# Triangular inverse on diagonal blocks of 64, with the last doubling for the corner alone, in a two-block transformer kernel

### Which function is being tuned?

```python
def step(state, inp):
    r_t, w_t, k_t, v_t, a_t, b_t = inp          # a = -kk, b = kk * a
    sa = jnp.einsum('bhvk,bhk->bhv', state, a_t)
    state = (state * w_t[:, :, None, :] + sa[..., None] * b_t[:, :, None, :]
             + v_t[..., None] * k_t[:, :, None, :])
    y_t = jnp.einsum('bhvk,bhk->bhv', state, r_t)
    return state, y_t
_, y = lax.scan(step, state0, xs)
```

```python
b = [0, 512, 1280, 1472, 1664, 1856, 2048, 2240, 2432, 2468]
a_, q, kc, vc, ksl, vsl, kw, vw, gl = [w[:, b[n]:b[n + 1]] for n in range(9)]
# u, v = gelu(a_); v = rmsnorm(v); gates = sigmoid(gl)
```

### What does the change do?

The matrices are held as their two diagonal blocks of 64 on partitions 0 to 63 and 64 to 127, each 64 columns wide (TN, TD, XD). Five levels run on these with matmuls of 64 rows, 64 columns and 64 moved elements, one for each diagonal block. The sixth computes only the lower-left corner of 64x64; the diagonal blocks are copied by ScalarE into the full TT, whose other corner is zeroed. The masks shrink to 64 columns. In the first block, the columns of the even projection are reordered so that the gated unit's come in the fourth group, its Gelu, square sum and square root move into the projection's side work, the gates' Sigmoid becomes Exp on ScalarE with an addition and a reciprocal on VectorE, and VectorE's side work gets a place ahead of each weight split as well as behind it (both mixers).

```diff
@@
     ("cm01", 30), ("cmadd", 30), ("inv", 8), ("gnot", 384), ("seg", 256),
-] + [(f"lv{m}", 128) for m in range(7)] + [(f"lt{m}", 128) for m in range(7)]
+] + [(f"lv{m}", 64) for m in range(6)] + [(f"lt{m}", 64) for m in range(6)] + [("id64", 64), ("free", 960)]
@@
                 dve_proj_tile(v, q, tag, 2 * g, Z)
+                next(side, None)
                 dve_split(v, q, *{0: (n0 + 5, n0 + 6), 1: (n0 + 7, n0 + 8), 2: (n0 + 9,)}.get(g, ()))
@@
                 q.own()
-                q.wait_ge(a_gate, 1)
                 v.tensor_tensor(cst[:, 1, a, :], cst[:, 1, a, :], gv[:, a, :, 0], ALU.mult).then_inc(*q.up(v_own))
@@
             copy_heads(act, q, eQT, 12, 3, [5, 6, 7], 0)
+            z_done(q, 0, 4)
+            act.activation(uv, eZ[:, :, 1536:2048], ACT.Gelu_apprx_tanh).then_inc(*q.up(a_uv))
+            q.wait_ge(v_ev, 3)
+            act.activation(ssq, ssq, ACT.Sqrt).then_inc(*q.up(a_uv))
             copy_heads(act, q, eKT[:, 0:4], 4, 6, [4], 0)
...
         def dve_even_early(v, q):
-            yield
-            yield
+            for _ in range(5):
+                yield
             copy_heads(v, q, QN, 12, 0, [4, 5, 6], 1)
...
             dve_rope(v, q, eZ, 0, 18, 64, 8, eTmp, v_ev)
+            yield
             yield
@@
+            q.wait_ge(a_uv, 1)
+            for a in range(2):
+                v.tensor_tensor_reduce(out=acc[:, a, :], in0=vS[:, a, :], in1=vS[:, a, :], scale=1.0, scalar=0.0,
+                                       op0=ALU.mult, op1=ALU.add, accum_out=ssq[:, a:a + 1]).then_inc(*q.up(v_own))
+            q.own()
+            v.tensor_scalar(ssq, ssq, 1.0 / 256, 1e-6, ALU.mult, ALU.add).then_inc(*q.up(v_ev))
+            yield
             yield
@@
             copy_heads(act, q, eKT[:, 8:12], 4, 8, [6], 0)
-            z_done(q, 0)
-            act.activation(uv, eZ[:, :, 1956:2468], ACT.Gelu_apprx_tanh).then_inc(*q.up(a_uv))
-            q.wait_ge(v_ev, 3)
-            act.activation(ssq, ssq, ACT.Sqrt).then_inc(*q.up(a_uv))
-            act.activation(gts, eZ[:, :, 1920:1956], ACT.Sigmoid).then_inc(*q.up(a_gate))
             for w in range(2):
...
                 act.activation(hidt[0:45, w, :], ps[0:45, 4 + w, 0:256], ACT.Gelu_apprx_tanh).then_inc(*q.up(a_hid))
+            z_done(q, 0)
+            act.activation(gts, eZ[:, :, 2432:2468], ACT.Exp, scale=-1.0).then_inc(*q.up(a_gate))
             act_attention(act, q, even_items, 0, 0, ePT, act_even_side(act, q))
...
-            q.wait_ge(a_uv, 1)
-            q.wait_ge(p_hT, 9)
-            for a in range(2):
-                q.own()
-                v.tensor_tensor_reduce(out=SQ[:, a, :], in0=vS[:, a, :], in1=vS[:, a, :], scale=1.0, scalar=0.0,
-                                       op0=ALU.mult, op1=ALU.add, accum_out=ssq[:, a:a + 1]).then_inc(*q.up(v_own))
-            q.own()
-            v.tensor_scalar(ssq, ssq, 1.0 / 256, 1e-6, ALU.mult, ALU.add).then_inc(*q.up(v_ev))
             q.wait_ge(a_uv, 2)
...
+            q.wait_ge(a_gate, 1)
+            v.tensor_scalar(gts, gts, 1.0, None, ALU.add).then_inc(*q.up(v_own))
+            q.own()
+            v.reciprocal(gts, gts).then_inc(*q.up(v_own))
@@
         def dve_odd_early(v, q, chosen_first):
+            yield
             z_done(q, 1, 1)
             dve_rope(v, q, oZ, 0, 5, 32, 4, oTmp, v_rope2)
+            yield
             yield
@@
                 v.tensor_tensor(w_, w_, KC("madd%d" % th), ALU.add).then_inc(*q.up(v_own))
+            yield
             z_done(q, 1, 3)
@@
         UT = lr.rearrange("p (c v) -> p c v", c=4)
-        TN = XG[:, 0:2048].rearrange("p (i t) -> p i t", i=16)
+        TN, TD = XG[:, 0:1024].rearrange("p (i t) -> p i t", i=16), XG[:, 1024:2048].rearrange("p (i t) -> p i t", i=16)
+        XD = XX[:, 0:1024].rearrange("p (i t) -> p i t", i=16)
         TT2 = [x.rearrange("p c t -> p (c t)").rearrange("p (i t) -> p i t", i=8) for x in (Rr, d4)]
         AV = AI.rearrange("p c t -> p (c t)").rearrange("p (i v) -> p i v", i=16)
-        WT = XX[:, 0:4, :]
-        YC = XX[:, 8:16, :].rearrange("p i t -> p (i t)").rearrange("p (j n) -> p j n", j=2)
-        YS = TN[:, 0:8, :].rearrange("p i t -> p (i t)").rearrange("p (j n) -> p j n", j=2)
+        WT = XX[:, 0:512].rearrange("p (c t) -> p c t", c=4)
+        YC = XX[:, 1024:2048].rearrange("p (j n) -> p j n", j=2)
+        YS = XG[:, 0:1024].rearrange("p (j n) -> p j n", j=2)
         Y = Rr
@@
+        HALVES = (slice(0, 64), slice(64, 128))
+        def masked(n, s):
+            return KC(n).bitcast(U32)[s].unsqueeze(1).broadcast_to([s.stop - s.start, 4, 64])
+        def four(b):
+            return ps[:, b, 0:256].rearrange("p (w t) -> p w t", w=4)
@@
                             a, b = GXt[r0:r0 + 64, c, j, 0, :], AI[r0:r0 + 64, c, 128 * j:128 * j + 128]
-                            m = pe.matmul(ps[:, 4 * way + i // 4, (i % 4) * 128:(i % 4) * 128 + 128], (a, b)[way], (b, a)[way], start=True, stop=True, skip_group_check=True)
+                            if way:
+                                m = pe.matmul(ps[:, 4 + i // 4, (i % 4) * 128:(i % 4) * 128 + 128], b, a, start=True, stop=True, skip_group_check=True)
+                            else:
+                                for d in HALVES:
+                                    m = pe.matmul(ps[d, i // 4, (i % 4) * 64:(i % 4) * 64 + 64], a[:, d], b[:, d], start=True, stop=True, skip_group_check=True)
                 m.then_inc(*q.up(p_gm))
@@
                     for w in range(4):
-                        i = 4 * s + w
-                        m = pe.matmul(ps[:, s, w * 128:(w + 1) * 128], GM[:, i, 0:128], TN[:, i, :], start=True, stop=True)
+                        i, o = 4 * s + w, slice(w * 64, w * 64 + 64)
+                        if n < 6:
+                            for d in HALVES:
+                                m = pe.matmul(ps[d, s, o], GM[d, i, d], TN[d, i, :], start=True, stop=True, skip_group_check=True)
+                        else:
+                            m = pe.matmul(ps[64:128, s, o], GM[0:64, i, 64:128], TN[0:64, i, :], start=True, stop=True, skip_group_check=True)
                     m.then_inc(*q.up(p_n1))
@@
                     if e >= 2:
-                        q.wait_ge(v_tt, e + 4)
+                        q.wait_ge(v_tt, e + 3)
                     for w in range(4):
-                        i = 4 * s + w
-                        m = pe.matmul(ps[:, b2, w * 128:(w + 1) * 128], XX[:, i, :], TT(i), start=True, stop=True)
+                        i, o = 4 * s + w, slice(w * 64, w * 64 + 64)
+                        if n < 6:
+                            for d in HALVES:
+                                m = pe.matmul(ps[d, b2, o], XD[d, i, :], TD[d, i, :], start=True, stop=True, skip_group_check=True)
+                        else:
+                            m = pe.matmul(ps[0:64, b2, o], XD[64:128, i, :], TD[64:128, i, :], start=True, stop=True, skip_group_check=True)
                     if n < 6:
...
                         for w in range(4):
-                            i = 4 * s + w
-                            m = pe.matmul(ps[:, b1, w * 128:(w + 1) * 128], TT(i), XX[:, i, :], start=True, stop=True)
+                            i, o = 4 * s + w, slice(w * 64, w * 64 + 64)
+                            for d in HALVES:
+                                m = pe.matmul(ps[d, b1, o], TD[d, i, :], XD[d, i, :], start=True, stop=True, skip_group_check=True)
                     m.then_inc(*q.up(p_n2))
@@
-            q.wait_ge(v_tt, 29)
-            q.wait_ge(a_n1, 24)
+            q.wait_ge(v_tt, 28)
+            q.wait_ge(a_n1, 28)
             for h in range(8):
@@
             q.wait_ge(p_raw, 6)
-            act.activation(TN, ident.unsqueeze(1).broadcast_to([P, 16, 128]), ACT.Copy).then_inc(*q.up(a_wk))
-            act.activation(TT2[1], ident.unsqueeze(1).broadcast_to([P, 8, 128]), ACT.Copy).then_inc(*q.up(a_wk))
+            act.activation(XG[:, 0:2048].rearrange("p (i t) -> p i t", i=32), KC("id64").unsqueeze(1).broadcast_to([P, 32, 64]), ACT.Copy).then_inc(*q.up(a_wk))
             for s in range(4):
@@
                 q.wait_ge(p_n1, e + 1)
-                act.activation(XX[:, 4 * s:4 * s + 4, :], bank4(s), ACT.Copy).then_inc(*q.up(a_n1))
+                d = HALVES[1] if e >= 20 else slice(0, 128)
+                act.activation(XD[d, 4 * s:4 * s + 4, :], four(s)[d], ACT.Copy).then_inc(*q.up(a_n1))
+            q.wait_ge(v_tt, 24)
+            for n in range(2):
+                for d in HALVES:
+                    act.activation(TT2[n][d, :, d], TD[d, 8 * n:8 * n + 8, :], ACT.Copy).then_inc(*q.up(a_n1))
             q.wait_ge(p_wk, 3)
@@
             q.own()
-            v.tensor_copy(TT2[0], ident.unsqueeze(1).broadcast_to([P, 8, 128])).then_inc(*q.up(v_tt))
+            for n in range(2):
+                v.memset(TT2[n][64:128, :, 0:64], 0.0).then_inc(*q.up(v_own))
             v.memset(zcol, 0.0).then_inc(*q.up(v_own))
             q.own()
```

(38 more changed lines are left out.)

### What did one profiled run look like?

The page is one execution under the profiler, slowest core; times in us unless marked ns, Lnnn a source line. Parts: engine busy times, 40 slices in busy tenths (PEclk is TensorE's granted clock), DMA queues, the critical chain, the costliest instruction groups (busy, mean ns, idle before and its releaser), DMA issues.

```text
span 1857.0 us, 29150 instructions
## 1 busy us (share of the span) xinstructions
PE 1735.3 (93%) x11882; PEld 1558.0 (84%) x11882; DVE 1289.7 (69%) x2282; ACT 907.2 (49%) x1676; POOL 11.1 (1%) x22
## 2 busy tenths in 40 slices
PE   5999999899999999998899999996798889999997
PEld 5999987799999999986899998994697866666665
DVE  6666853778787888868678886758664666666664
ACT  5444633554445444453544446442321566666663
POOL 0000010000000000000000000000000000000000
PEclk9999996899999999998899998998898889999998
DMA  7555532056664656640345663530100548888871
GB/s 312 225 195 192 191 127 91 23 205 229 248 241 169 234 223 249 247 181 24 137 170 217 255 234 124 205 137 0 46 1 24 204 161 338 339 339 340 339 295 68
DMA packets 48518, 351.81 MB, mean 189 GB/s; under 512 B 5504, under 2 KB 5632, under 8 KB 6144
## 3 DMA queue, kind: packets, MB, share of 16 engines
q1 hardware_dynamic: 47952, 348.07, 49.1%
q10 hardware_dynamic: 432, 1.87, 0.2%
HBM read 348.87 MB, written 1.05 MB: 188 GB/s over the span
## 4 chain that ended last, share of the span: by engine, by line
PE 83%; DVE 10%; ACT 3%; issue 1%; DMA 1%; ACTq 0%; DVEq 0%; SPq 0%
PE ps L394 21%; PE ps L395 20%; PE ps L396 20%; PE ps L2676 6%; PE ps L1852 2%; DVE WL L388 2%; PE ps L1047 1%; PE ps L1962 1%; PE ps L1942 1%; PE ps L1968 1%; PE ps L975 1%; PE ps L1438 1%; DVE acc L721 1%; PE ps L1014 1%; DMA ring<-in_w 1%
## 5 line engine op out<-in xcount | busy, mean ns | idle before, releaser
L394 PE MATMUL ps<-HH,WH 128*128 128x256 f32 x1696 | 489.0, 288 | 28.7 <-DVE WL L388 23.5
L388 DVE TENSOR_TENSOR WL<-ring,WH 128x512 fp32r<-128x512 f32 x728 | 448.6, 686 | 51.8 <-ACT WH L380 47.7
L395 PE MATMUL ps<-HL,WH 128*128 128x256 f32 x1696 | 484.1, 285 | 0.0
L396 PE MATMUL ps<-HH,WL 128*128 128x256 f32 x1696 | 483.6, 285 | 0.0
L380 ACT ACTIVATE WH<-ring 128x512 fp32r<-128x512 f32 x728 | 391.4, 618 | 95.6 <-PE ps L396 81.4
L394 PEld LDWEIGHTS ps<-HH,WH 128*128 128x128 f32 x1696 | 325.1, 192 | 31.1 <-DVE WL L388 18.1
L395 PEld LDWEIGHTS ps<-HL,WH 128*128 128x128 f32 x1696 | 325.2, 192 | 0.1
L396 PEld LDWEIGHTS ps<-HH,WL 128*128 128x128 f32 x1696 | 325.2, 192 | 0.0
L2628 DVE TENSOR_TENSOR EL<-ring,EH 128x1024 fp32r<-128x1024 f32 x140 | 164.9, 1221 | 73.6 <-ACT EH L2621 73.6
L394 PE MATMUL ps<-AH,WH 128*128 128x256 f32 x704 | 201.1, 286 | 7.2 <-DVE AL L690 7.2
L669 ACT ACTIVATE AF<-AF 128x256 f32<-128x256 f32 x88 | 36.8, 418 | 349.2 <-DVE AF L686 349.2
(11 more groups left out here) (495 smaller groups left out, 2570.8 us busy)
## 6 DMA issues: line engine op xcount, KB each, us to landing
ring<-in_w SPq DMA_DIRECT2D x292, 1024.0 KB, 4.9
AR<-in_w SPq DMA_DIRECT2D x35, 1024.0 KB, 4.8
cols<-in_s SPq DMA_DIRECT2D x1, 2994.0 KB, 13.1
cons<-in_k ACTq DMA_DIRECT2D x1, 1698.0 KB, 13.6
XT<-in_x SPq DMA_DIRECT2D x1, 1024.0 KB, 5.3
out<-SQ SPq DMA_DIRECT2D x4, 256.0 KB, 2.3
cols<-in_s ACTq DMA_DIRECT2D x1, 126.0 KB, 5.5
pos<-in_p ACTq DMA_DIRECT2D x1, 1.0 KB, 7.6
```

Of the source, the lines that this page charges most:

```text
L388: ins = v.tensor_tensor(lo(n)[:, s], ring[:, i % RING, s], hi(n)[:, s].bitcast(F32), ALU.subtract)
L394: pe.matmul(out, ah, bh, start=start, stop=False, skip_group_check=skip)
L395: pe.matmul(out, ah, bl, start=False, stop=False, skip_group_check=skip)
L396: return pe.matmul(out, al, bh, start=False, stop=stop, skip_group_check=skip)
```

### What were the times without the change?

| | us |
|---|---|
| median of 3 runs | 1847.59 (1844.2 to 1859.84) |
| the profiled execution: own time, span | 1858.84, 1857.0 |
| TensorE busy | 1735.3 (93%) |
| VectorE busy | 1289.7 (69%) |
| ScalarE busy | 907.2 (49%) |
| mean granted TensorE clock | 0.955 of full speed |
| first matmul of the doubling (L1942) to the first behind it (L1974) | 1335.0 to 1399.7 |

### Did it help?

The edit saved 1.3% of the run time.

| | before | with the change |
|---|---|---|
| median, us | 1847.99 (1844.2 to 1859.84, 4 runs) | 1828.01 (1825.43 to 1830.3, 4 runs) |
| ratio | | 0.9873, 95% interval 0.9836 to 0.991 |
| profiled execution: own time, span | 1858.84, 1857.0 | 1830.3, 1828.5 |
| mean granted TensorE clock in it | 0.955 | 0.953 |
| doubling, first matmul to the first behind it | 1335.0 to 1399.7: 64.7 | 1332.8 to 1370.3: 37.5 |

A forecast was written before the change was run, and what follows sets the result against it. TensorE was taken to bound the doubling stage, 64.7 us on the chain; about 24 us saved there, less 1.3 us of later attention, gave about 22.5 us net: 1825 us, range 1812 to 1843.

The forecast's parts named there:

- TensorE is the limit, and twice the matmuls at a quarter of the size are shorter: Five doubling levels: 192 passes of 32 ns, 6.2 us a level in place of 10.7; about 33 us with stalls.
- The gain is two quarters of the array working together: Doubling levels: passes alternate between two diagonal quarters; less overlap, 40 ns or more, likeliest reason for within 1% (0.27).
- VectorE fits behind it, with a stall of 1 us in two levels: Doubling levels: eight predicated copies near 0.40 us plus a 1.9 us mask fit; only levels two and three stall.
- The corner level at 7.7 us: Last doubling level: 32 passes in one quarter don't overlap, about 65 ns each; 7.7 us against 11.6.
- The four new ScalarE copies: Last doubling level: they hide behind TensorE's matmuls.
- The mixers' edits: attention 1.3 us later, nothing gained: First block: Gelu and norm move under a busy projection, no gain; Exp and reciprocal delay attention about 1.3 us.
- The risk named, that quarter-array matmuls don't hold the full clock: Doubling: a level would take over 12.4 us and the kernel 1857 us; slower by over 1% had 0.07.

The follow-up runs named there:

- first comparison: The full change timed against the kernel before, 4 runs each: 1828.01 us against 1847.99, ratio 0.9873.
- second comparison: The full change, unchanged, timed again beside the kernel before on another chip, in more rounds: 1822.4 us against 1851.2, ratio 0.9847.

### Why the prediction came true, and which terms were off

The main cause: the faster inverse of the triangular matrices is nearly the whole gain. Its six doubling levels took 64.7 us of TensorE's uninterrupted work before and 37.5 us after, and the chain that sets the end ran through them. With the inverse's change alone the kernel took 1824.2 us against 1853.9. With the mixers' edits alone it took 1854.6 us, no difference by the medians, though some 4 us less than before at an equal mean clock.

- **TensorE is the limit, and twice the matmuls at a quarter of the size are shorter.** Right. A level went from 96 passes of 112 ns to 192 passes of 29 ns, 10.7 to 5.6 us. The prediction took 32 ns a pass from a neighbouring stage that alternates column halves. That was the mis-sized term: 3 ns on 960 passes are 3 us, most of the difference between the 24 us foretold for the stage and the 27 measured.
- **The gain is two quarters of the array working together.** Right, and shown. With every pass in one quarter, same number, same shapes, a pass took 58 ns at full clock in place of 29. At 58 ns a level would take 11.1 us (an estimate), more than the 10.7 before: without the overlap the smaller matmuls bring nothing. The Trainium skill, "TensorEngine Tiling (Array Packing)", Key Properties, says that different tiles can load weights and multiply in parallel; the 29 against 58 ns agree.
- **VectorE fits behind it, with a stall of 1 us in two levels.** Right. The predicated copy took 0.44 us at half width (0.40 foretold, 0.73 before), and the two levels with extra vector work took, from their first pass to that of the next level, 6.7 and 6.2 us in place of 5.6: 1.7 us lost for 2 foretold.
- **The corner level at 7.7 us.** Near: 8.0 measured, 11.1 before. The prediction set it against 11.6, a row that runs 0.5 us past the end of the stage; its sum did not use that figure. The four new ScalarE copies hid behind TensorE. What the corner level brings by itself, apart from the narrower blocks, was not tried.
- **The mixers' edits: attention 1.3 us later, nothing gained.** The first half was right: the gates' Exp, the addition and the reciprocal of 128x72 (0.60 us) stood ahead of the first reduction, which came at 291.05 us in place of 289.81, 1.2 us later. The attention ended 1.7 us later, at 364.5, but its clock was 0.54 over 30 us where before had 0.57, so that figure is not the edits' alone. The second half, nothing gained, was wrong at equal clock. The prediction overlooked the odd mixer, where the added place for side work lets VectorE start the index scores at 829.9 in place of 838.2 us. The first selection was done 5 us earlier, and from those scores' matmuls to the first transpose of the output the mixer took 74.7 us in place of 76.5, at a lower clock (0.72 against 0.82 from 856 to 910 us). With these edits alone the ratio to before was 1.0011 (0.9964 to 1.0058). But at a mean clock of 0.955 that kernel took 1855.6 us against 1860.6, and at 0.957 it took 1850.4 and 1853.5 against 1855.9; by all executions the edits are worth 3 to 4 us at equal clock (an estimate, give or take 2). Where in the kernel they arise, beyond the 1.8 us of the odd mixer, was not traced. Whether the edits also lower the clock, which on average was 0.956 with them and 0.959 without, stays open.
- **The risk named, that quarter-array matmuls don't hold the full clock.** It did not come: 1.00 through all levels. But it was the right thing to fear. With all passes in one quarter the clock fell to 0.50 within some 3 us of the stage's start, although TensorE was never idle, and the kernel took 1911 us.
- **1825 us against 1828.0.** Net 20 us in the first comparison, where 22.5 was foretold and the doubling stage alone has 27. The missing part goes with the clock: executions of one kernel lie up to 21 us apart, in step with their mean granted clock (one profiled execution had 1.00 over the same 30 us of attention where before had 0.57, without a difference in that code). All four executions of the full change in the first comparison had a low one, 0.953 to 0.955. In a second comparison with more rounds the gain was 28.8 us, and at equal clock it is 30 to 32. So the sum was 6 to 9 us too small: 3 us in the length of a pass, and 4 to 5 us in the mixers' edits, put at a loss of 1.3 where they gained 3 to 4. It hit the first measurement partly by luck.

### What carries over to other kernels?

When matrices have an empty or separately solvable half, work on diagonal blocks of 64 and give TensorE consecutive matmuls in different quarters: 192 passes at 29 ns beat 96 at 112. The gain hangs on both quarters being busy: with one of them alone the passes were twice as long (58 ns), and the clock fell as well, so blocks that all land in one quarter may be slower than full matrices. Compare two kernels at equal mean clock before explaining a difference of half a per cent, and before calling an edit worthless: the mixers' edits looked like nothing by the medians and like 3 to 4 us at equal clock.

### What did the runs show of the hardware that was not expected?

- TensorE's clock fell from 1.00 to 0.50 under uninterrupted matmuls (busy 2.00 of 2.00 us, and later 20.50 of 20.50), when all of them used one quarter of the array (64 rows, 64 columns) and each pair had the same matrices; the same number of passes spread over two quarters held 1.00 for 30 us. Whether the one quarter or the repeated data is the reason was not separated. The Trainium skill, "TensorE: Matmul & The Clock Gate", Part 1, says that the gate follows how busy the engine has been; if that is the busy time that the profile shows, the engine should have kept its clock, and here it did not. The profile's busy time alone did not foretell the clock.
- Runs of eight passes in one quarter and eight in the other took 36 ns a pass, against 29 alternating and 58 in one quarter. By the recorded starts, passes of the next program line, in the other quarter, began before the last ones of the line ahead (1330.85 against 1331.02 us).
- The attention's 30 us run at either level of the clock with identical code, for a reason that no run shows: 156 passes at 0.57 in one execution, 216 at 1.00 in another.
